# Recurrence of a two-block kernel: four state products of a pair in a row, states in places of their own, and a norm on four columns

### What is the reference?

```python
def hgrn2(q, f_raw, i, lb):
    qf = silu(q) * HGRN_EXPAND ** -0.5
    f = lb + (1.0 - lb) * sigmoid(f_raw)
    g, k, v = log(f), 1.0 - f, i
    def step(state, inp):                       # one chunk
        qc, kc, vc, gc = inp
        bcum = cumsum(gc, axis=2)
        o_inter = einsum('bhtk,bhkv->bhtv', qc * exp(bcum), state)
        scores = sum(qc[t] * exp(bcum[t] - bcum[s]) * kc[s])       # s <= t
        o_intra = einsum('bhts,bhsv->bhtv', scores, vc)
        b_last = bcum[:, :, -1:, :]
        new_state = exp(b_last) * state + einsum('bhsk,bhsv->bhkv', kc * exp(b_last - bcum), vc)
        return new_state, o_inter + o_intra

# second block, per position
a = dsa_attention(q_a, rms_norm_2(c_kv, kv_norm_g), q_idx, k_idx, w_idx, rel_bias, w_uk, w_uv) * silu(gate_a)
r = rms_norm_2(hgrn2(q_h, f_h, i_h, lb), hgrn_norm_g) * silu(gate_h)
h = layer_norm_2(DN_ALPHA * h + concat(a, r) @ w_out, ln_g, ln_b)
```

### Which lines change?

- A pair's steps after its levels are now: `decayed`, the output of chunk 0, half of the pair's latents' products (`v2` for the first pair, `kh` for the second), the four state products `u_h` in a row, more TensorE work (the projection `f` of head 3 for the first pair, the other two `kh` for the second), and then the outputs of chunks 1 to 3. The states after chunks 0 to 2 lie in the tile `hk`, each in its own place.
- `hk` held the keys, and the forget values of the second pair now lie in tiles of the levels (`he`), as heads 2 and 3 are projected while the first pair's tile `hf` is in use. The keys of the second pair are made from them later (`keeps`). The first pair's outputs lie in tiles of `qa`.
- The squares and their sums (`h_norm`) of the first pair stand behind the projection `hq` of head 2, those of the second pair behind the first scores of attention.
- The latents' squares are summed on four columns, 4 x (128 x 1); root and reciprocal are taken on 128 x 4; `v2` takes the scale in its copy out of PSUM; the latents themselves are multiplied later by the inverse turned by TensorE (`c_turn`), ahead of `kh`.
- The query projection `qa` and `gate2` change places in the second pair's levels. The rounds of the search stay out of the steps from `decayed` to `v2`, `kh` and `c_turn`, and out of the last levels of both pairs; before, a chunk step took at most one half round, and only the first pair's last levels took none.

```diff
@@ -149,38 +149,46 @@
     return [rows[len(rows) * k // n:len(rows) * (k + 1) // n] for k in range(n)]
 
 
-def heads_steps(g, pair, fillers, beside):
+def level_steps(g, pair, fillers):
 
     yield ("begun", g, pair)
     for lev in range(len(LEVELS) + 1):
         yield from fillers[lev]
         yield ("level", g, pair, lev)
-    if pair == 0:
-        yield ("c_sq", g)
+
+
+def chunk_steps(g, pair, turning, adding):
+
     yield ("decayed", g, pair)
-    for b in range(BG):
-        yield ("chunk", g, pair, b)
-        yield from beside[b]
-    yield ("h_norm", g, pair)
+    yield ("o_h", g, pair, 0)
+    yield from turning
+    yield from [("u_h", g, pair, b) for b in range(BG)]
+    yield from adding
+    yield from [("o_h", g, pair, b) for b in range(1, BG)]
 
 
 def plain_steps(g):
 
-    kh = [[("kh", g, b)] for b in range(BG)]
-    v2 = [[("v2", g, b)] for b in range(BG)]
-    gate_h = [[("c", g)]] + [[("gate_h", g, j)] for j in range(3)]
+    kh = [("kh", g, b) for b in range(BG)]
+    v2 = [("v2", g, b) for b in range(BG)]
     norm = {k: [(k, g - 1)] if g > 0 else [] for k in ("2mean", "2square", "2var", "2scale", "2store")}
     first, last = spread(index_rows(g, (0, 1)), 4), spread(index_rows(g, (2, 3)), 4)
     yield from [("ki", g), *norm["2mean"], ("qi", g, 0), ("qi", g, 1), *norm["2square"], ("wi", g), ("f", g, 0), *norm["2var"], *first[0],
                 *norm["2scale"], ("f", g, 1), *first[1], ("hq", g, 0), *norm["2store"], *first[2], ("hq", g, 1), *first[3]]
-    yield from heads_steps(g, 0, [[("i", g, b)] + last[b] for b in range(BG)] + gate_h, v2)
-    yield from [("f", g, 2), ("h_inverse", g, 0), ("f", g, 3), ("h_turn", g, 0), ("hq", g, 2), ("hq", g, 3), ("gate_h", g, 3)]
-    yield from heads_steps(g, 1, [[("qa", g, j)] for j in range(4)] + [[("gate2", g, j)] for j in range(4)], kh)
-
-
-WEIGHT_OF_STEP = {"f": 7.0, "hq": 7.0, "gate_h": 7.0, "gate2": 7.0, "qa": 7.0, "c": 7.0, "level": 2.0, "chunk": 3.0,
-                  "decayed": 2.0, "h_norm": 3.0, "v2": 1.0}
-UNWEIGHTED = (("gate_h", 3), ("hq", 3), ("qa", 0))
+    yield from level_steps(g, 0, [[("i", g, b)] + last[b] for b in range(BG)]
+                           + [[("c", g)], [("gate_h", g, 0), ("c_sq", g)], [("gate_h", g, 1)], [("gate_h", g, 2)]])
+    yield ("f", g, 2)
+    yield from chunk_steps(g, 0, v2[0:2], [("f", g, 3)])
+    yield from v2[2:4] + [("c_turn", g), ("hq", g, 2), ("h_norm", g, 0), ("hq", g, 3), ("h_inverse", g, 0), ("gate_h", g, 3)]
+    yield from level_steps(g, 1, [[], [("gate2", g, 0), ("h_turn", g, 0)]] + [[("gate2", g, j)] for j in range(1, 4)]
+                           + [[("qa", g, j)] for j in range(3)])
+    yield ("qa", g, 3)
+    yield from chunk_steps(g, 1, kh[0:2], kh[2:4])
+
+
+WEIGHT_OF_STEP = {"f": 7.0, "hq": 7.0, "gate_h": 7.0, "gate2": 7.0, "qa": 7.0, "c": 7.0, "level": 2.0, "h_norm": 1.0}
+UNWEIGHTED = (("gate_h", 3), ("hq", 3))
+CLOSED = ("decayed", "o_h", "u_h", "v2", "kh", "c_sq", "c_turn", "h_inverse")
 
 
 def weight_of_step(st):
@@ -191,8 +199,7 @@
 def held(plain, n):
 
     st, after = plain[n], plain[n + 1]
-    return any(a[0] == "c_sq" or (a[0] == "level" and a[2] == 0 and a[3] == len(LEVELS)) for a in (st, after)) \
-        or (st[0] == "level" and st[2] == 0 and st[3] == len(LEVELS) - 1)
+    return any(a[0] == "level" and a[3] == len(LEVELS) for a in (st, after)) or (st[0] == "level" and st[3] == len(LEVELS) - 1)
 
 
 def second_steps(g):
@@ -209,7 +216,7 @@
             yield ("bracket", g)
         if first < n < last:
             passed += weight_of_step(st)
-            due = 0 if held(plain, n) else 2 * ROUNDS if st[0] not in ("decayed", "chunk", "v2", "kh") else 1
+            due = 0 if held(plain, n) or st[0] in CLOSED else 2 * ROUNDS
             while due > 0 and r < 2 * ROUNDS and passed >= (r + 0.5) * total / (2 * ROUNDS):
                 yield ("round", g, r // 2, r % 2)
                 r += 1
@@ -228,8 +235,8 @@
         return [(*step, e) for e in range(2)]
     if kind == "decayed":
         return [("kd_t", *step[1:], b) for b in range(BG)]
-    if kind == "chunk":
-        return [("o_h", *step[1:]), ("u_h", *step[1:])]
+    if kind == "c_turn":
+        return [("c_t", g)]
     if kind == "h_norm":
         return [("h_sq", *step[1:])]
     if kind == "h_turn":
@@ -302,12 +309,15 @@
 
     def scores(u):
         i, p = units[u]
-        return ([("meta_score", i)] if p == 0 else []) + [("score", u, c) for c in range(len(far_chunks(i)) + 1)] + [("exp", u)]
+        return ([("meta_score", i)] if p == 0 else []) + [("score", u, c) for c in range(len(far_chunks(i)) + 1)] \
+            + ([("h_norm", g, 1)] if u == 0 else []) + [("exp", u)]
 
     for u in range(LEAD[g]):
         yield from scores(u)
-        if u == 0 and g >= 2:
-            yield ("heads", g)
+        if u == 0:
+            yield ("h_inverse", g, 1)
+            if g >= 2:
+                yield ("heads", g)
     for u, (i, p) in enumerate(units):
         count = prob_tiles(i)
         ahead = scores(u + LEAD[g]) if u + LEAD[g] < len(units) else []
...
@@ -528,6 +540,8 @@
         head_std = alloc(two, "head_std", [P, 2, BG])
         head_inv = alloc(two, "head_inv", [P, 2, BG])
         decay = alloc(two, "decay", [P, 2, BG])
+        c_std = alloc(two, "c_std", [P, BG])
+        c_inv = alloc(two, "c_inv", [P, BG])
         two.close()
         probs_1 = probs[:, 0:S], probs[:, S:2 * S]
         turned_1 = lat[:, :, :].rearrange("p j t -> p (j t)").rearrange("p (k q) -> p k q", k=NB)
@@ -578,6 +592,22 @@
         def he_of(g):
 
             return y_of(g)[:, 0:2, :], kh[:, g, 0:2, :]
+
+        def forget_of(g, pair):
+
+            return he_of(g)[0] if pair else hf
+
+        def outputs_of(pair):
+
+            return hb if pair else qa[:, 0:2, :]
+
+        def squares_of_heads(pair):
+
+            return hk if pair else qa[:, 2:4, :]
+
+        def state_of(pair, e, b):
+
+            return hk[:, e, (b - 1) * P:b * P] if 0 < b < BG else state[:, 2 * pair + e, :]
 
         def ha_of(g):
 
...
@@ -946,7 +969,7 @@
                     b, e = halved(hb, P // 2), halved(he[0], P // 2)
                     pool.tensor_tensor(e, b[:, :, P - 1:P].broadcast_to([P, 2 * BG, P]), b, ALU.subtract).then_inc(lev_diff, 1)
 
-                wait_tile(pool, "gate2", g, 3)
+                wait_tile(pool, "qa", g, 3)
                 for b in range(BG):
                     i = BG * g + b
                     pool.wait_ge(sel_made, i + 1)
@@ -1128,6 +1151,18 @@
                     act.wait_ge(lev_diff, 15 * (2 * g + pair) + 2 * (lev + 1))
                     A_(he[lev % 2], he[lev % 2], ACT.Exp).then_inc(lev_exp, 1)
 
+            def gates_and_roots(g, pair):
+
+                gates = y_of(g)[:, 4:7, :] if pair == 0 else y_of(g)[:, 7, :]
+                for j in (range(3) if pair == 0 else (3,)):
+                    wait_drained(act, "gate_h", g, j)
+                A_(gates, gates, ACT.Silu).then_inc(gates_made, 1)
+                wait_tile(act, "h_sq", g, pair)
+                if 2 * g + pair > 0:
+                    act.wait_ge(heads_inverse, 2 * g + pair)
+                drains(A_(head_std[:].rearrange("p e b -> p (e b)"), bank("h_sq", g, pair)[:, 0:2 * BG], ACT.Sqrt,
+                          scale=1.0 / P, bias=eps[:, 0:1]), "h_sq", g, pair)
+
             for g in range(G):
                 he = he_of(g)
                 for st in second_steps(g):
@@ -1135,11 +1170,11 @@
                     if kind == "f":
                         h = st[2]
                         if h == 2:
-                            wait_tile(act, "u_h", g, 0, BG - 1)
+                            wait_tile(act, "kd_t", g, 0, BG - 1)
                         elif h == 0 and g == 0:
                             act.wait_ge(u_meta, 2)
                         wait_tile(act, *st)
-                        drains(A_(hf[:, h % 2, :], bank(*st)[:], ACT.Sigmoid), *st)
+                        drains(A_(forget_of(g, h // 2)[:, h % 2, :], bank(*st)[:], ACT.Sigmoid), *st)
                     elif kind == "2square":
                         squares_of("2", st[1], y_of(g))
                     elif kind == "2store":
@@ -1153,7 +1188,7 @@
                             act.wait_ge(lev_made, level_no(g, 1, 0))
                         if h % 2 == 0:
                             act.wait_ge(f_made, 2 + 2 * g + h // 2)
-                            A_(hf, hf, ACT.Ln).then_inc(f_log, 1)
+                            A_(hf, forget_of(g, h // 2), ACT.Ln).then_inc(f_log, 1)
                         drains(A_(hqb[:, h % 2, :], bank(*st)[:], ACT.Silu), *st)
                     elif kind == "begun":
                         act_level(g, st[2], 0)
@@ -1180,13 +1215,16 @@
                         drains(A_(c_g, bank(*st)[:], ACT.Copy, scale=vec[:, VEC["kv_g2"]:VEC["kv_g2"] + 1]), *st)
                     elif kind == "c_sq":
                         wait_tile(act, *st)
-                        act.wait_ge(std_read, C_STD[g])
```

(154 more changed lines are left out.)

### What does the profiler show before the change?

One profiled execution on the slowest core, in us unless ns is written; L12 is line 12 of the kernel. 1 busy time (PEld: TensorE's weight loads), 2 busy tenths in 40 slices (PEclk: granted clock), 3 DMA queues, 4 the chain that ended last, 5 costly groups with the idle time before them and its releaser, 6 DMA issues.

```text
span 3726.0 us, 45663 instructions
## 1 busy us (share of the span) xinstructions
PE 3439.0 (92%) x17264; PEld 1836.2 (49%) x17264; DVE 1975.7 (53%) x4860; ACT 1350.3 (36%) x2565; POOL 413.3 (11%) x445
## 2 busy tenths in 40 slices
PE   7999999999999999999989989999898898797887
PEld 3344544454455445445554445744445643445653
DVE  3406722662274337335561567716777616878752
ACT  1212202221132213123241455514765515766551
POOL 0001011002100210011121101111011111010100
PEclk9999999999999999989989999999898999998999
DMA  5121013002300210141103210031110031110002
GB/s 181 53 68 63 1 62 119 18 7 74 119 2 24 88 65 1 46 154 56 60 24 110 74 51 26 24 111 61 50 43 1 24 116 46 49 54 1 1 17 75
DMA packets 72058, 206.27 MB, mean 55 GB/s; under 512 B 6392, under 2 KB 7968, under 8 KB 71584
## 3 DMA queue, kind: packets, MB, share of 16 engines
q1 hardware_dynamic: 63504, 187.61, 15.1%
q10 hardware_dynamic: 8336, 15.74, 1.1%
HBM read 185.75 MB, written 17.58 MB: 55 GB/s over the span
## 4 chain that ended last, share of the span: by engine, by line
PE 75%; DVE 11%; ACT 7%; issue 5%; DMA 1%; SPq 0%; POOL 0%; ACTq 0%; DVEq 0%; POOLq 0%
PE bank L1879 40%; PE o_acc L1999 6%; PE bank L1982 6%; PE bank L2228 3%; PE bank L1989 3%; PE bank L2109 3%; PE bank L2240 2%; PE o_acc L2254 2%; PE bank L2141 2%; ACT prob_t L1112 2%; ACT pt_last L1112 1%; PE bank L2080 1%; DVE tmp L1588 1%; PE bank L1910 1%; PE bank L1916 1%
## 5 line engine op out<-in xcount | busy, mean ns | idle before, releaser
L1879 PE MATMUL bank<-group_even,weights 128*128 128x512 f32 x1376 | 606.9, 599 | 18.6 <-DMA weights<-in_w_in_kv 12.9
L1879 PE MATMUL bank<-group_odd,weights 128*128 128x512 f32 x1376 | 607.2, 598 | 6.2 <-ACT tmp L1098 6.2
L1879 PE MATMUL bank<-y_all,weights 128*128 128x512 f32 x1024 | 443.3, 595 | 12.8 <-DVE y_all L1439 6.0
L1879 PEld LDWEIGHTS bank<-group_even,weights 128*128 128x128 f32 x1376 | 262.2, 193 | 339.3 <-issue 339.1
L1879 PEld LDWEIGHTS bank<-group_odd,weights 128*128 128x128 f32 x1376 | 262.0, 192 | 328.0 <-issue 327.7
L1057 ACT ACTIVATE probs<-probs,stat 128x512 f32<-128x512 f32 x256 | 181.7, 711 | 422.4 <-DVE stat L1352 422.4
L1879 PEld LDWEIGHTS bank<-y_all,weights 128*128 128x128 f32 x1024 | 194.5, 191 | 259.2 <-issue 242.2
L1999 PEld LDWEIGHTS o_acc<-lat,val 128*128 128x128 f32 x2048 | 240.7, 196 | 44.4 <-issue 40.3
L1999 PE MATMUL o_acc<-lat,val 128*128 128x128 f32 x2048 | 250.2, 282 | 7.9 <-DVE lat L1417 7.8
L1982 PE MATMUL bank<-k_nope,q_nope 128*32 128x512 f32 x2048 | 233.0, 595 | 0.0
L1403 DVE CUSTOM_DVE_ANT_0 probs<-bank,mask 128x512 f32<-128x512 f32 x256 | 161.4, 687 | 101.3 <-PE bank L1989 101.3
(11 more groups left out here) (382 smaller groups left out, 5050.3 us busy)
## 6 DMA issues: line engine op xcount, KB each, us to landing
weights<-in_w_in SPq DMA_DIRECT2D x101, 512.0 KB, 3.5
weights<-in_w_in_q SPq DMA_DIRECT2D x64, 512.0 KB, 3.4
weights<-in_w_out SPq DMA_DIRECT2D x64, 512.0 KB, 3.5
weights<-in_w_i SPq DMA_DIRECT2D x20, 512.0 KB, 3.5
group_even<-in_x_t SPq DMA_DIRECT2D x8, 1024.0 KB, 7.8
group_odd<-in_x_t SPq DMA_DIRECT2D x8, 1024.0 KB, 9.0
group_even<-x_t SPq DMA_DIRECT2D x8, 1024.0 KB, 8.4
group_odd<-x_t SPq DMA_DIRECT2D x8, 1024.0 KB, 7.9
```

What stands on the lines that cost most here:

```text
L1879: ins = M(bank(*name)[:], ring[n % SLOTS][:, k * P:(k + 1) * P], rhs[:, k, :], start=(k == 0), stop=(k == chunks - 1))
```

### What were the times without the change?

| | before |
|---|---|
| median of 3 runs | 3724.75 us (3723.52 to 3727.62) |
| the profiled execution: time, span | 3727.84 us, 3726.0 us |
| mean granted TensorE clock | 0.962 of full speed |
| PE (TensorE) busy | 3439.0 us, 92% |
| DVE (VectorE) busy | 1975.7 us, 53% |
| ACT (ScalarE) busy | 1350.3 us, 36% |
| POOL (GpSimd) busy | 413.3 us, 11% |
| chain that ended last | PE 75%, DVE 11%, ACT 7%, issue 5% |

### What was expected?

TensorE was taken to set the pace in the second block, idle only where the step list makes it wait. 3725 - 62 - 12 + 4 + 20 was given as 3655 us; likeliest 3665 us, range 3635 to 3702.

### Faster or slower?

Change in run time: +1.6%.

The changed kernel takes 3783.63 us (median of 4 runs, 3781.73 to 3784.44) against 3725.55 us before on the same chip: a ratio of 1.0156, with a 95% interval of 1.0143 to 1.0169. It is 58 us slower; 3665 us had been forecast.

The account below looks back on a forecast made before the run.

Parts of the forecast that it names:

- The waits at the four places go: TensorE's waits for the heads' squares, last decayed keys, state updates and latents' norm: 62 of 76.5 us would go.
- The rounds must share the projections and levels, 20 us: Search rounds that ran inside the chunks move to projections and levels; 20 us of TensorE waits come back at levels.
- 12 us come back from the clock: TensorE products run slower after waits; about 1.5 us for each of eight long waits would be saved, 12 us.
- 4 more for the added transposes: Transposes of the inverse add under 1 us in each of four groups, 4 us in all.
- The likeliest case: Whole kernel at 3665 us, above the stated sum, as the last two groups may be bound by VectorE.
- The strongest way to the slower side: VectorE limits groups 2 and 3, 76.5 us return at levels, attention's start adds 10 us: about 3735 us; slower 0.05.

### Why was the prediction wrong?

**The main cause.** The changed kernel takes 3783.6 us against 3725.6 us, 58 us more. Rounds of the search that fall due in the last levels, which take none, heap up ahead of the turn of the decayed keys: six half rounds in the first pair, seven in the second. ScalarE works in the order of its list, so its four short copies of the turned keys (1.17 us together) wait behind them, and TensorE waits for the copies: 74.2 us in six waits that did not exist before. Moving just 13 half rounds of each group to that place in the otherwise untouched old kernel took it from 3723.8 to 3784.1 us; spreading the rounds of the changed kernel by the old rule, with at most one half round behind a projection `f` as well, took it from 3783.6 to 3724.6 us. So the heap costs 60 us with the old order of the recurrence, and with the new one its removal, the rest of the rounds being spread anew too, gives back 59 us.

**"The waits at the four places go": right, and more than forecast.** 62 of 76.5 us were expected to go. In the changed kernel the waits for squares fell from 32.2 to 0.5 us, and those for the last decayed keys (23.6 us), the states (11.7 us) and the latents' norm (9.0 us) are gone from the list. What the sum left out is that the same work can wait one step later: 28.1 us stand at three lines that the old list did not have, ScalarE's copies of the recurrence's outputs (13.1 us), the first scores of attention (8.9 us) and the inverse of the heads' norm (6.1 us). The first of them is again the search: three half rounds stand behind the projection of head 3, ahead of these copies, and with all comparisons cut to 16 keys that wait is 2.3 us.

**"The rounds must share the projections and levels, 20 us": the step that failed.** The direction was seen, but its place and size were not. The forecast took the rounds as spread evenly and priced VectorE's load; it never wrote out the new list of steps. Written out, it shows six and seven half rounds in a row. ScalarE, not VectorE, was the engine that mattered; the row from which the forecast took VectorE's 17.24 of 20 us had ScalarE at 16.56 us. In the last group a half round takes 2.55 us of ScalarE's time, two short waits for VectorE's new thresholds (0.70 us each) shared out over the six; they run from 3268.44 to 3283.75 us, 15.3 us, and 14.37 us was waited. The kernel before shows the same comparisons at 1.13 us each, two to a half round, so most of this could have been computed ahead. The heap also gets no cover from the projection it stands behind: ScalarE's instruction that reads the projection comes first, and ScalarE sat idle 8.04 us beside it. The waits at the level products, the only place that was priced, rose by 41 us from 15.4 us (12.6 and 2.8) to 56.2 us (52.5 and 3.7). 24.3 us of the 56.2 us are at the first levels of the second pairs, from which the change took the projection ahead. At all other levels the rise is 16.5 us, near the 20 us forecast for levels. So the term was not so much too small as blind to the wait that matters: the 74.2 us for the copies stand in no term of the sum.

**"12 us come back from the clock": in part, and not what failed.** The products at the places that no longer wait did get faster, by the sums over all of them: the squares' from 21.8 to 18.4 us, the turns of the keys from 12.1 to 8.3 us, v2 from 20.7 to 18.9 us, 9.0 us together. But new waits left new slow stretches: behind the wait of 14.37 us the v2 product took 2.05 us against 1.10 us ahead of it, from 3284 to 3288 us the granted clock was 0.50, the lower of TensorE's two levels (1.2 GHz), and the level products rose from 131.6 to 142.3 us. The mean granted clock fell from 0.962 to 0.956, yet TensorE's busy time as a whole fell by 10.5 us. The forecast had it fall by 8 us (12 less, 4 more for the added transposes). So nearly the whole miss lies in the waits: the forecast had them shrink by 42 us, and they grew by 67.9 us.

**The addition.** 3725 - 62 - 12 + 4 + 20 is 3675, not the 3655 of the forecast. The likeliest case of 3665 us would by its own terms have been higher still; the measured time lies outside the range of 3635 to 3702 us either way.

**The strongest way to the slower side: the right source, at the wrong place.** It had all 76.5 us return as waits at the levels, through VectorE, and gave 3735 us; any slower outcome had a chance of 0.05. With the heap in place the levels are not what costs most: with the comparisons of the heap alone cut to 16 keys the kernel took 3738.2 us, 45.4 us less, at nearly the same level waits (52.4 against 52.5 us).

**Even without the heap the gain forecast was not there.** With the rounds spread as above, the new order of the recurrence only equals the kernel before (0.9998, 0.9989 to 1.0007). Its wait list shows where the removed 76.5 us went: 31.6 us more at the levels, 13.8 us for the copies of the turned keys, 11.5 us for the copies of the outputs, 9.2 us at the first scores and 6.1 us for the inverse, 72.2 us together. Two of these places say what the order itself does. First, the projection that now covers the last decayed keys of the second pair used to cover its first level. That level waits in every group, 27.9 us in all:

```profile
1805.67 3.78 PE L2210 MATMUL bank<-probs 128*128 128x128 f32 x16 [4.67 <-DVE probs L1712]
...
2221.13 3.78 PE L2210 MATMUL bank<-probs 128*128 128x128 f32 x16 [4.95 <-DVE probs L1712]
...
2705.42 3.78 PE L2210 MATMUL bank<-probs 128*128 128x128 f32 x16 [7.75 <-DVE probs L1712]
...
3289.22 3.78 PE L2210 MATMUL bank<-probs 128*128 128x128 f32 x16 [10.54 <-DVE probs L1712]
```

With the projection back ahead of that level, the kernel took 3703.2 us, 21.4 us less, though 20.1 us of waits for the last decayed keys returned. The forecast counted what each projection would cover at its new place and nothing for what it uncovered. Second, the start of a group's attention moved less than TensorE's work: in the last group TensorE reached its first score product 13.1 us earlier than before (3392.2 against 3405.3 us), but VectorE's selection of keys (1.95, 3.62, 1.95, 1.89 and 0.59 us in a row) still stood ahead of the first maximum, and TensorE waited 6.07 us for it. The first exponential started only 5.5 us earlier (3409.83 against 3415.36 us). Before:

```profile
3405.34 1.14 PE L2209 MATMUL bank<-c_meta,qa 128*128 128x32 f32 x8
...
3415.36 1.68 ACT L1248 ACTIVATE y_all<-y_all,stat 128x1664 f32<-128x1664 f32 x1 [3.84 <-DVE stat L1814]
```

With the new order and the spread rounds:

```profile
3392.22 0.98 PE L2274 MATMUL bank<-c_meta,qa 128*128 128x32 f32 x8
...
3401.82 2.89 PE L2293 MATMUL bank<-kh,qa 64*128 64x384 f32 x10 [6.07 <-DVE s_meta L1834]
...
3409.83 1.68 ACT L1284 ACTIVATE y_all<-y_all,stat 128x1664 f32<-128x1664 f32 x1
```

On ScalarE's order, the Trainium skill, in "Perfetto Trace Analysis", section "Tensor Engine Instruction (MATMUL, LD_WEIGHTS)", says that the execution queues of ScalarE and VectorE are strictly first in, first out. The trace agrees: the keys were turned at 3267.45 us, and their copies ran at 3283.65 us, directly behind the last half round. The same page of the Trainium skill, in "Identifying Performance Opportunities", section "Optimization Strategy", says that a gap that keeps returning on the engine that should be saturated can mean too few SBUF or PSUM buffers. Here the gap ends when a PSUM bank comes free, but no run had more banks, and the old order speaks against that reading: there the state products, which read the copies themselves, waited 89.6 us for the same copies.

### What carries over to other kernels?

Where background work is spread by a quota over a list of steps, closing steps to it, or lifting the limit of a step, moves the debt to the first open one: print the list after the edit and look for runs of it ahead of short copies that TensorE waits for. Price such a run by the engine that empties PSUM. And when a product is moved to cover a wait, look up what it covered at its old place; a wait list that shrinks at the four lines aimed at says nothing until all its lines are added up.

### What did the runs show of the hardware?

TensorE needed no long wait to come back at a slower rate. In the changed kernel sixteen level products took 3.78 us behind a wait of 4.66 us, against 1.95 us for sixteen of the same with no wait ahead of them:

```profile
1806.52 3.78 PE L2208 MATMUL bank<-probs 128*128 128x128 f32 x16 [4.66 <-DVE probs L1710]
...
3257.76 1.95 PE L2208 MATMUL bank<-probs 128*128 128x128 f32 x16
```

So such a wait costs about 1.8 us beyond its own length here, near the 1.6 us that two rows of the kernel before had given (3.57 less 1.95 us).
